# A hybrid decoder step with both layers written out and the first group's page tiles inside the input projection

## The edit

Both layers are written out, so that every wait is for a constant. The 16 tiles of the first group are done in the input projection, one behind each of its chunks 11 to 26 (in order of issue); their loads are put between the weight loads, and four consecutive tiles now belong to the four sequences of the group, so that four score products are issued together, to four different column blocks. The window products are also issued together, with the keys kept in four places by ScalarE and VectorE. The projection uses two banks instead of four and the token-major transposes one instead of two. The second group stays behind the first, with products in turns as well.

```diff
+Z_TILE = 11
...
+        kt4 = kt[:, :, :].rearrange("p a (b n) -> p (a b) n", b=2)
+        kwin_t = (kt[:, 0, :], kt[:, 1, :], regr[:, 1].rearrange("p f n -> p (f n)"), pt[:, 9:13, :].rearrange("p a b -> p (a b)"))
...
-            with sp.Fori(0, layers) as l:
+            for l in range(layers):
...
-                    b, m = t // 4, t % 4
+                    b, m = 4 * (t // 16) + t % 4, t % 16 // 4
...
-                for u in range(NZ // 2):
+                def z_unit(u):
                     c = Z_ORDER[2 * u]
                     col = 128 * c if c < 10 else DIL_COL + 128 * (c - 10)
                     free_of(l, u)
                     load(f"z{u}", slot(u % W_SLOTS, KC, 256), w_in[ld, :, col:col + 256].rearrange("o (k p) n -> p (o k) n", p=128))
-                for c in range(2):
-                    u = U_CMP + c
-                    free_of(l, u)
+
+                def cmp_unit(c):
+                    free_of(l, U_CMP + c)
                     for h in range(2):
                         load(f"cmp{c}", slot(2 + c, 16, 128)[:, 8 * h:8 * h + 8], cmp_w1[ld, c, 1024 * h:1024 * h + 1024].rearrange("o (j p) e -> p (o j) e", p=128))
+
+
+                todo = [(2 * u - 7, z_unit, u) for u in range(NZ // 2)] + [(2 * (U_CMP + c) - 7, cmp_unit, c) for c in range(2)]
+                todo += [(Z_TILE + t - 4, load_tile, t) for t in range(4, 20)]
+                for _, issue, x in sorted(todo, key=lambda e: e[0]):
+                    issue(x)
...
-                for t in range(4, 20):
-                    load_tile(t)
...
-                for t in range(4, 18):
+                for t in range(4, 20):
                     load_tile(t)
                 lend(0, 0)
                 lend(0, 1)
                 load_kv(2)
-                for t in range(18, 32):
+                for t in range(20, 32):
...
+                def keep_keys(t, b):
+
+                    g, n = t // 16, t % 16
+                    act.wait_ge(kst.sem, kst.after(l, t + 1))
+                    if n and n % 4 == 0:
+                        act.wait_ge(k_scores.sem, k_scores.after(l, 5 * g + n // 4))
+                    A.copy(kt4[:, n % 4].rearrange("p (q s) -> p s q", s=2),
+                           bank(b, 0, 256).rearrange("p (s q) -> p s q", s=2)).then_inc(kt_ev.sem, 1)
+
                 k = 0
                 for i, c in enumerate(Z_ORDER):
                     if i == 4:
@@ -882,12 +899,13 @@
                     if c in TM_COL:
                         col = TM_COL[c]
                         act.wait_ge(tm_t.sem, tm_t.after(l, k + 1))
-                        A.copy(tm[:, 0:2, col:col + 128], bank(4 + k % 2, 0, 256).rearrange("p (t f) -> p t f", t=2))
-                        A.copy(tm[0:ND, 2, col:col + 128], bank(4 + k % 2, 256, 128, 0, ND)).then_inc(tm_ev.sem, 1)
+                        A.copy(tm[:, 0:2, col:col + 128], bank(2, 0, 256).rearrange("p (t f) -> p t f", t=2))
+                        A.copy(tm[0:ND, 2, col:col + 128], bank(2, 256, 128, 0, ND)).then_inc(tm_ev.sem, 1)
                         k += 1
-                    if i == 20:
-                        regroup(0)
-                        regroup(1)
+                    if Z_TILE <= i < Z_TILE + 16:
+                        keep_keys(i - Z_TILE, 3)
+                    if Z_TILE - 1 <= i < Z_TILE + 16:
+                        regroup(i - Z_TILE + 1)
                     if c == 8:
 
                         act.wait_ge(z_ev.sem, z_ev.after(l, i + 1))
@@ -906,21 +924,14 @@
                                  bias=prmc[:, R_MERGE + j:R_MERGE + j + 1]).then_inc(gt_ev.sem, 1)
 
                 for g in range(2):
-                    for e in range(20 * g, 20 * g + 20):
-                        n = e % 20
-                        if n < 16 and e:
-                            regroup(16 * g + n + 1)
-                        if n < 16:
-                            act.wait_ge(kst.sem, kst.after(l, 16 * g + n + 1))
-                        else:
-                            act.wait_ge(wint.sem, wint.after(l, 4 * g + n - 15))
-                        if e >= 2:
-                            act.wait_ge(k_scores.sem, k_scores.after(l, e - 1))
-                        if n < 16:
-                            A.copy(kt[:, e % 2, 0:256].rearrange("p (q s) -> p s q", s=2),
-                                   bank(2 + e % 2, 0, 256).rearrange("p (s q) -> p s q", s=2)).then_inc(kt_ev.sem, 1)
-                        else:
-                            A.copy(kt[:, e % 2, :], bank(2 + e % 2)).then_inc(kt_ev.sem, 1)
+                    for t in range(16, 32 if g else 16):
+                        regroup(t + 1)
+                        keep_keys(t, 2 + t % 2)
+                    for i in range(2):
+                        act.wait_ge(wint.sem, wint.after(l, 4 * g + i + 1))
+                        if i == 0:
+                            act.wait_ge(k_scores.sem, k_scores.after(l, 5 * g + 4))
+                        A.copy(kwin_t[i], bank(2 + i)).then_inc(kw_a.sem, 1)
...
+                def keep_cmp(t, b):
+
+                    a = C_PRM if t == 32 else 64 * (t % 4) + 16 * (t % 16 // 4)
+                    dve.wait_ge(cmpt.sem, cmpt.after(l, t + 1))
+                    V.tensor_copy(tcmp[:, :, :, a:a + 16], bank(b).rearrange("p (f n j) -> p f j n", f=4, n=16)).then_inc(t_ev.sem, 1)
...
-                    V.tensor_scalar(dst, bank(i % 4, 0, TOK), prmc[:, c:c + 1], scale, ALU.add, ALU.mult).then_inc(z_ev.sem, 1)
+                    V.tensor_scalar(dst, bank(i % 2, 0, TOK), prmc[:, c:c + 1], scale, ALU.add, ALU.mult).then_inc(z_ev.sem, 1)
...
+                    if i == Z_TILE:
                         dve.wait_ge(s_toep.sem, 16)
                         for q in range(4):
                             V.tensor_copy(tcmp[:, q, :, C_PE:C_PE + 2],
                                           prmc[:, R_PE + 16 * (q // 2):R_PE + 16 * (q // 2) + 16].rearrange("p (h j) -> p j h", h=2))
-                    for t in range(16 * g, 17 * g + 16):
-                        a = C_PRM if t == 32 else 16 * (t % 16)
-                        dve.wait_ge(cmpt.sem, cmpt.after(l, t + 1))
-                        V.tensor_copy(tcmp[:, :, :, a:a + 16], bank(t % 2).rearrange("p (f n j) -> p f j n", f=4, n=16)).then_inc(t_ev.sem, 1)
+                    if Z_TILE <= i < Z_TILE + 16:
+                        keep_cmp(i - Z_TILE, 6)
+
+
+                S = st[:, 0]
+                for g in range(2):
+                    for t in range(16, 33 if g else 16):
+                        keep_cmp(t, t % 2)
+                    for i in range(2, 4):
+                        dve.wait_ge(wint.sem, wint.after(l, 4 * g + i + 1))
+                        V.tensor_copy(kwin_t[i], bank(i - 2)).then_inc(kw_d.sem, 1)
...
-            with pe.Fori(0, layers) as l:
+            for l in range(layers):
...
-                    if k >= 2:
-                        pe.wait_ge(tm_ev.sem, tm_ev.after(l, k - 1))
+                    if k:
+                        pe.wait_ge(tm_ev.sem, tm_ev.after(l, k))
                     src = zf[:, ZF_OF[c]] if c in ZF_OF else ztmp[:, tmp_of.index(c) % 2]
-                    tr(bank(4 + k % 2, 0, 128), src[:, 0:128])
-                    tr(bank(4 + k % 2, 128, 128), src[:, 128:256])
-                    tr(bank(4 + k % 2, 256, 128, 0, ND), src[:, 256:TOK]).then_inc(tm_t.sem, 1)
+                    tr(bank(2, 0, 128), src[:, 0:128])
+                    tr(bank(2, 128, 128), src[:, 128:256])
+                    tr(bank(2, 256, 128, 0, ND), src[:, 256:TOK]).then_inc(tm_t.sem, 1)
+
+                def transposed_keys(t, b):
+                    pe.wait_ge(pg_rdy[t % PG_SLOTS].sem, pg_rdy[t % PG_SLOTS].after(l, 16 * (t // 4 + 1)))
+                    pe.wait_ge(pg2_rdy[t % PG_SLOTS].sem, pg2_rdy[t % PG_SLOTS].after(l, 16 * (t // 4 + 1)))
+                    for s in range(2):
+                        last = tr(bank(b, 128 * s, 128), pages[:, t % PG_SLOTS, s, 256:384])
+                    last.then_inc(kst.sem, 1)
+
+                def transposed_cmp(t, b):
+                    pe.wait_ge(rg.sem, rg.after(l, t + 1))
+                    for f in range(4):
+                        last = tr(bank(b, 128 * f, 128), regr[:, t % 2, f])
+                    last.then_inc(cmpt.sem, 1)
+
+                def page_scores(g, m):
+                    pe.wait_ge(kt_ev.sem, kt_ev.after(l, 16 * g + 4 * m + 4))
+                    for i in range(4):
+                        last = mm(bank(4 + m // 2, 256 * (m % 2), 256, 32 * i, 32 * i + 32), qn[:, 4 * g + i], kt4[:, i])
+                    last.then_inc(k_scores.sem, 1)
...
-                    if i >= 4:
-                        pe.wait_ge(z_ev.sem, z_ev.after(l, i - 3))
+                    if i >= 2:
+                        pe.wait_ge(z_ev.sem, z_ev.after(l, i - 1))
                     w = slot(u % W_SLOTS, KC, 256)
                     for k in range(KC):
```

(112 more changed lines are left out.)

## What the kernel has to compute

```python
z = jnp.einsum('btd,dn->btn', x, w_in) + b_in
...
hid = jax.nn.gelu(jnp.einsum('bnchf,cfe->bnche', chunks[:, :-1], w1h[:, 0])
                  + jnp.einsum('bnchf,cfe->bnche', chunks[:, 1:], w1h[:, 1])
                  + pe_term[:, None, :])
cmp = jnp.einsum('bnche,ced->bnchd', hid, w2)
...
ls = jnp.einsum('bhgqd,bhqkld->bhgqkl', qh, kvs[..., 0, :])
...
lw = jnp.einsum('bhgqd,bkhd->bhgqk', qh, kvw[:, :, 0]) + bias_nsa[:, :, t5_bucket(dist_w)]
...
past = pool[page_table].reshape((dec_b, past_len) + pool.shape[2:])
ys, kvn, wn, dn = decoder_layer(ys, past, cache_nsa_win[l], [c[l] for c in dil_caches], *weights)
```

## The kernel as it stood

| | us |
|---|---|
| median of 3 runs (lowest, highest) | 1607.89 (1606.84, 1609.41) |
| the profiled execution: its own time, its span | 1611.74, 1610.1 |
| TensorE matmul busy | 1486.2 (92%) |
| VectorE, ScalarE, GpSimd busy | 333.9, 302.3, 156.6 |
| first layer, input projection with its last transposes | 52 to 168 |
| first layer, first group: page tiles, then window keys | 168.9 to 196.2, to 202.8 |
| first layer, second group: page tiles, then window keys | 255.4 to 282.0, to 289.1 |

### Profiler output for the unedited kernel

One profiled execution on the slowest core, in us unless ns is written; L12 is line 12 of the kernel. 1 busy time (PEld: TensorE's weight loads), 2 busy tenths in 40 slices (PEclk: granted clock), 3 DMA queues, 4 the chain that ended last, 5 costly groups with the idle time before them and its releaser, 6 DMA issues.

```text
span 1610.1 us, 24232 instructions
## 1 busy us (share of the span) xinstructions
PE 1486.2 (92%) x8234; PEld 1114.2 (69%) x8234; DVE 333.9 (21%) x825; ACT 302.3 (19%) x769; POOL 156.6 (10%) x256
## 2 busy tenths in 40 slices
PE   6999888989999899999989989698999989999996
PEld 4677465767767677777757757366777667777774
DVE  1011313044432211100021120413444221110002
ACT  0201414124320211100020132322433011110002
POOL 2010232400000000000201014150000010000000
PEclk9899998999999999999999999899999999999998
DMA  8853635475566455556664455456656545655561
GB/s 217 247 163 113 156 108 157 133 265 200 198 201 216 156 183 185 196 178 243 214 175 142 129 140 149 117 148 211 225 203 218 203 149 182 208 182 183 185 234 52
DMA packets 212572, 288.40 MB, mean 179 GB/s; under 512 B 14070, under 2 KB 201672, under 8 KB 211144
## 3 DMA queue, kind: packets, MB, share of 16 engines
q1 hardware_dynamic: 194870, 190.47, 38.5%
q10 hardware_dynamic: 7538, 71.31, 11.7%
q0 software_dynamic: 10048, 25.19, 5.8%
HBM read 277.03 MB, written 72.49 MB: 217 GB/s over the span
## 4 chain that ended last, share of the span: by engine, by line
PE 84%; DMA 5%; DVE 4%; issue 3%; ACT 2%; SPq 1%; POOLq 1%; POOL 0%; DVEq 0%; ACTq 0%
PE psum L1470 77%; PE psum L1474 6%; DMA pages<-in_cache_nsa_kv 3%; DMA block_no<-const_block_no 1%; DVE arena L1443 0%; POOLq L736 0%; DVE pt L1346 0%; ACT regrouped L872 0%; ACT xT L1088 0%; SPq L465 0%; SPq L492 0%; ACT logit L992 0%; DVE arena L1446 0%; DVE arena L1441 0%; SPq L506 0%
## 5 line engine op out<-in xcount | busy, mean ns | idle before, releaser
L1470 PE MATMUL psum<-arena,w_ring 128*128 128x288 f32 (+2 forms) x2816 | 679.6, 404 | 12.6 <-ACT arena L1088 9.3
L1470 PEld LDWEIGHTS psum<-arena,w_ring 128*128 128x128 f32 x2816 | 536.5, 191 | 157.1 <-issue 17.7
L1470 PE MATMUL psum<-xT,w_ring 128*128 128x288 f32 x1408 | 360.6, 411 | 0.0
L1470 PEld LDWEIGHTS psum<-xT,w_ring 128*128 128x128 f32 x1408 | 262.8, 191 | 75.3 <-issue 7.9
L1081 ACT ACTIVATE arena<-arena 128x576 f32<-128x576 f32 x16 | 10.7, 683 | 370.4 <-DVE arena L1441 370.4
L1452 DVE TENSOR_TENSOR arena<-arena 128x288 f32 x64 | 29.3, 458 | 224.2 <-ACT arena L1098 224.2
L1098 ACT ACTIVATE arena<-psum 128x288 f32<-128x288 f32 x64 | 26.2, 410 | 221.5 <-PE psum L1470 221.5
L1470 PE MATMUL psum<-arena 64*128 64x128 f32 (+6 forms) x310 | 55.9, 379 | 12.8 <-DMA arena<-const_oh_pcmp 10.1
L750 POOL DMA_DIRECT2D pages<-in_cache_nsa_kv x64 | 38.3, 598 | 299.7 <-ACT regrouped L872 206.6
L1202 DVE COPY arena<-psum 128x512 f32<-128x512 f32 x66 | 45.6, 692 | 88.0 <-PE psum L1474 88.0
L1474 PE MATMUL psum<-ident,regrouped 128*128 128x128 f32 x364 | 55.9, 282 | 5.9 <-ACT regrouped L872 5.2
(11 more groups left out here) (226 smaller groups left out, 1143.7 us busy)
## 6 DMA issues: line engine op xcount, KB each, us to landing
w_ring<-in_w_ff SPq DMA_DIRECT2D x64, 1024.0 KB, 5.3
w_ring<-in_w_in SPq DMA_DIRECT2D x44, 1024.0 KB, 5.6
out<-in_cache_dil_w ACTq DMA_DIRECT2D x8, 1984.0 KB
pages<-in_cache_nsa_kv POOLq DMA_DIRECT2D x64, 192.0 KB, 4.3
pages<-in_cache_nsa_kv SPq DMA_DIRECT2D x64, 192.0 KB, 4.6
w_ring<-in_w_o SPq DMA_DIRECT2D x8, 1024.0 KB, 7.4
out<-in_cache_nsa_win ACTq DMA_DIRECT2D x8, 992.0 KB
arena<-in_cache_dil_w SPq DMA_DIRECT2D x46, 128.0 KB, 4.7
```

Of the source, the lines that this page charges most:

```text
L1470: return T.matmul(out, w, x, start=start, stop=stop, **kw)
```

## A guess before measuring

TensorE was taken to bound the kernel almost everywhere (92% busy), except each layer's two page stages. First group nothing, second group 11 us, constant waits and no loop end 3: -14 us, to 1594 us, range 1574 to 1606.

## On the chip

Run time stayed within half a per cent, down by 0.45%.

The changed kernel takes 1602.30 us in the median of 8 runs (1599.93 to 1605.27), against 1609.72 us for the kernel before in 8 runs (1604.20 to 1612.69), which include the three of the table above. The ratio is 0.9955, with a 95% interval of 0.9941 to 0.9970: faster by 7 us.

The account below looks back on a forecast made before the run.

Parts of the forecast that it names:

- The lockstep: Input projection, ten iterations with tile and token-major copies: TensorE waits on ScalarE's copies and regrouping, about 1.4 us each, 14 a layer.
- The first group gains nothing: First group's page stage, moved into the input projection: 36 us after the change against 35 before, so no gain.
- the 0.8 of the forecast: First group's 16 tiles inside the input projection: each costs TensorE 0.8 us, 12.8 us in all.
- Products in turns: Score products using four column groups in turns: four page products 0.6 us instead of 2.2, the window's four about 1.3, not 3.9.
- The second group saves 5 to 6 us a layer: Second group's page stage: 3 us less on tiles and 2 to 3 in the window, 11 us in all.
- The half on the window: Second group's window part: saves 2 to 3 us a layer.
- The half on the page part: Second group's page tiles: still bound by refills, at perhaps 1.5 us a tile, 3 us less.
- Constant waits and no loop end: Written-out layers, whole kernel: may give 3 us more, by estimate.
- The sum: Whole kernel: -14 us, to 1594 us; faster 0.81, same 0.10, slower 0.09.
- The strongest way to a slower kernel: Input projection: ScalarE chain of 2.5 us an iteration, or page loads delaying weights; first group loses 12 us a layer, 1618 us.

## Looking back

### Why the forecast had the direction right and twice the size

**The main cause of the measured outcome.** The change takes 35.8 us of busy time from TensorE, above all by running four score products side by side (the page products alone went from 39.8 to 11.6 us), and little of it reaches the kernel's time, for one reason in each group of sequences. In the first group, whose tiles moved into the input projection, one order of instructions on ScalarE costs about 27 us over both layers; the forecast had this. In the second group faster products only make TensorE wait for page loads (3.09 and 4.18 us for the fifth tile of each layer), and its page tiles take 1.3 and 1.2 us longer where 3 us less was forecast; the forecast did not have this, and it is the main reason why the gain is half of the forecast. On the first: in the ten chunks of each layer that have both a page tile and token-major transposes, ScalarE copies the transposes out before it keeps the tile's keys. TensorE makes those transposes only after the next chunk, and needs the keys kept right behind them, so the two engines move in lockstep: 6.32 us a chunk instead of 4.87. With the two turned round a chunk took 4.86 us and the whole kernel 0.979 (0.9771 to 0.9809) of the kernel before, against 0.9955 for the change as it is.

**The lockstep, forecast at 1.4 us in ten chunks a layer.** Right: it measured 1.45 us in the chunks of the trace. The forecast read it from the order of the diff and three copy durations, before any trace of the change.

**The first group gains nothing, 36 us against 35.** Near: the stretch from the first projection chunk to the first compression got shorter by 1.6 and 1.1 us. The tile's own transposes cost 0.66 us behind a chunk (4.54 us with a tile in the changed kernel, 3.88 for a bare chunk, 150.10 to 153.98, before), not the 0.8 of the forecast. That gives 16 x 0.14 = 2.2 us a layer.

**Products in turns at 0.6 instead of 2.2 us for four pages, 1.3 instead of 3.9 for the window.** Right: the starts in the changed kernel's trace are 0.57 us apart for four page products, 281.35 to 281.92, and 1.0 for the window's, 284.49 to 285.48.

**The second group saves 5 to 6 us a layer.** This is the step that failed. It measured 1.1 and 1.2 us. The half on the window was about right: 2.4 us saved where 2 to 3 were forecast, of which 0.5 is only the prompt's own compression tile, which now stands ahead of the window keys instead of between them. The half on the page part, 3 us less because a tile would take TensorE less time, was wrong: that part got 1.3 and 1.2 us longer. About half of the increase is that same compression tile. The rest goes, as far as is known, with TensorE's clock, for which the forecast had no term: in the first layer the granted clock was 0.52 from 259.2 to 262.4 us, behind the wait for the fifth tile, and 0.51 from 269.7 to 276.5, where the kernel before had only 3 us at 0.52; in the second layer it was 0.51 for 6.2 us, where the kernel before had 1.00. Four compression transposes, four score products and two key transposes took 2.7 us there, where the same take 1.5 us in the projection, and the chain that ends last in that part runs through them, because a page buffer is loaded again only after its transposes. By this I estimate that the low clock costs the first layer about 1.2 us; no run shows it alone.

The forecast named the refill of buffers as the limit and then still let TensorE's work shorten the round. With the score products of the second group cut to 16 of 256 columns in the kernel before, the page part kept its length within 0.4 and 0.7 us and the kernel took 0.9995 (0.9983 to 1.0007) of its time: less work for TensorE there brought nothing, though in that run too the granted clock was lower, 0.87 and 0.81 in the two page parts against 0.94 and 1.00. With a third of the bytes loaded in the changed kernel, the part fell by 4.5 and 5.9 us, and the DMA engines went from busy in nearly every slice to mostly idle. In that part the loads are the first limit, with GpSimd's issues and ScalarE's regrouping close below, and faster products only make TensorE arrive earlier and wait, 3.09 us for the fifth tile of the first layer. Over two layers the step promised 11 us and brought 2.3.

**Constant waits and no loop end, 3 us by estimate.** With the layers written out and nothing else changed, the kernel took 0.9989 (0.9974 to 1.0004) of the time of before, 1.7 us less. The interval reaches from 4.2 us less to 0.6 more, so it holds zero and also the 3 us of the estimate, which rested on no row.

**The sum.** Forecast -14 us, measured -7.4. The stretches of the two traces give -3.1 for the projection with the first group, -1.4 for the softmax chain between the groups, -2.3 for the second group and -0.9 ahead of the first layer, -7.7 in all; a last -3.3 goes with a higher granted clock in unchanged code. Against the forecast, some 9 us are missing from the second group. Everything else brought 5.4 us, where the forecast had only the 3 us of the written-out waits; how much of the 5.4 is theirs is not shown. Without this surplus, which the forecast did not foresee, the total would have been further off.

**The strongest way to a slower kernel** was a ScalarE chain of 2.5 us an iteration or page loads holding up the weights. Neither came. In the input projection of the changed kernel TensorE waits for no weights and no pages, only for ScalarE: 8.9 us for the key copy and 1.6 for the regrouping in the first layer.

### What to carry to other kernels

When work of one stage is spread over another, write down each helper engine's order beside TensorE's, one iteration at a time: an item that becomes ready one iteration later must not stand ahead of one that is ready now. Here turning the order round was worth more than three times what the whole change brought. And before a saving on an engine is counted in a stage, look at what that stage waits for last: if the DMA row stands near 9 in every slice, as it does here, count bytes first. Look also at what the freed engine does next: here it waited, and its granted clock was at the lower level after that.

### What was not expected of the hardware

Short products in four column groups gained more than the passes' lengths suggest: 128 passes with a mean of 437 ns took 11.6 us, 91 ns for each, and four window products of two passes each took 1.0 us by their starts where one alone had taken 0.98.

A transpose's cost went with what TensorE did just before it. Two key transposes took 0.21 us by their starts right behind a projection chunk (114.81 to 115.02) or behind other transposes (169.59 to 169.80, in the page part of before), and 0.27 behind a score product (172.24 to 172.51, before). At a granted clock of 0.52 they took 0.48 (261.94 to 262.42).

Less work for TensorE did not bring as much less busy time: with 11.5 us of score products taken from the second group of the kernel before, its busy time in the two page parts fell by 6.1 us, as the mean granted clock there went from 0.94 and 1.00 to 0.87 and 0.81.

Waits on constants instead of computed values brought GpSimd's page load issues from 1.46 to 1.49 us apart down to 1.33 to 1.36, and the kernel showed no measurable gain from it.
